# Rotated keys and queries kept in SBUF between two stages, and the extending rows mostly written by GpSimd

**Trace summary.** One profiled execution on the slowest core, in us unless ns is written; L12 is line 12 of the kernel. 1 busy time (PEld: TensorE's weight loads), 2 busy tenths in 40 slices (PEclk: granted clock), 3 DMA queues, 4 the chain that ended last, 5 costly groups with the idle time before them and its releaser, 6 DMA issues. The chain is left out here.

```text
span 1020.5 us, 16771 instructions; the slowest of 8 cores (1014.1 to 1020.5 us)
## 1 busy us (share of the span) xinstructions
PE 874.4 (86%) x6646; PEld 797.3 (78%) x6646; DVE 639.1 (63%) x1381; ACT 394.4 (39%) x731; POOL 118.4 (12%) x94
## 2 busy tenths in 40 slices
PE   5899998888167867778999989988999799999995
PEld 4799987878134435467888878987999799999995
DVE  5733686657375564766677787642868686666444
ACT  4423444244237233023333322323645464444441
POOL 4311132123111010000000000000000100000001
PEclk9999999999559888889999999995999989999998
DMA  6514232341701000111111110210565446655651
GB/s 155 146 41 156 101 110 108 112 137 53 177 28 29 13 16 24 43 31 30 30 30 30 29 30 22 74 70 21 186 185 167 144 146 185 182 186 168 198 176 42
DMA packets 60413, 97.26 MB, mean 95 GB/s; under 512 B 26864, under 2 KB 37680, under 8 KB 60208
## 3 DMA queue, kind: packets, MB, share of 16 engines
q1 hardware_dynamic: 60176, 95.67, 31.8%
q0 software_dynamic: 160, 0.52, 0.3%
HBM read 82.67 MB, written 13.50 MB: 94 GB/s over the span
## 5 line engine op out<-in xcount | busy, mean ns | idle before, releaser
L87 PE MATMUL fi_b<-fi_h_hi,fi_whi 128*128 128x256 f32 x480 | 139.8, 291 | 9.1 <-DVE fi_h_lo L2013 9.1
L87 PE MATMUL pr_u_ps<-pr_h_hi,pr_whi 128*128 128x258 f32 x456 | 134.6, 295 | 8.1 <-DVE pr_wlo L813 7.1
L87 PE MATMUL fi_b<-fi_h_hi,fi_wlo 128*128 128x256 f32 x480 | 137.9, 287 | 0.0
L87 PE MATMUL fi_b<-fi_h_lo,fi_whi 128*128 128x256 f32 x480 | 137.9, 287 | 0.0
L87 PE MATMUL pr_u_ps<-pr_h_lo,pr_whi 128*128 128x258 f32 x456 | 129.8, 285 | 0.0
L87 PE MATMUL pr_u_ps<-pr_h_hi,pr_wlo 128*128 128x258 f32 x456 | 129.6, 284 | 0.0
L2003 DVE TENSOR_TENSOR fi_wlo<-spare,fi_whi 128x1024 fp32r<-128x1024 f32 (+1 forms) x100 | 119.3, 1197 | 12.9 <-ACT fi_whi L1907 9.8
L1907 ACT ACTIVATE fi_whi<-spare 128x1024 fp32r<-128x1024 f32 (+1 forms) x100 | 103.2, 1034 | 27.7 <-PE fi_b L87 22.9
L87 PEld LDWEIGHTS fi_b<-fi_h_hi,fi_whi 128*128 128x128 f32 x480 | 94.3, 196 | 10.6 <-issue 5.8
L87 PEld LDWEIGHTS pr_u_ps<-pr_h_hi,pr_whi 128*128 128x128 f32 x456 | 87.3, 192 | 11.6 <-DVE pr_wlo L813 7.6
L87 PEld LDWEIGHTS fi_b<-fi_h_hi,fi_wlo 128*128 128x128 f32 x480 | 94.6, 197 | 0.0
(11 more groups left out here) (321 smaller groups left out, 1992.5 us busy)
## 6 DMA issues: line engine op xcount, KB each, us to landing
spare<-w_rest SPq DMA_DIRECT2D x92, 512.0 KB, 3.9
pr_w<-w_in SPq DMA_DIRECT2D x21, 512.0 KB, 4.8
uT<-branches SPq DMA_DIRECT2D x9, 512.0 KB, 3.1
pp_work<-xT SPq DMA_DIRECT2D x16, 258.0 KB, 4.3
blocks_a<-rf_abk SPq DMA_DIRECT2D x12, 256.0 KB, 2.4
spare<-w_rest SPq DMA_DIRECT2D x8, 384.0 KB, 3.9
blocks_a<-rw_abk SPq DMA_DIRECT2D x8, 256.0 KB, 2.4
rf_abk<-uT SPq DMA_DIRECT2D x14, 128.0 KB, 2.3
```

The source lines that it names most:

```text
L87: mm = pe.matmul(out, w[a](k), x[b](k), start=start and k == 0 and part == 0, stop=stop and k == kt - 1 and part == 2)
```

**Timings so far.**

| what | value |
|---|---|
| median of 3 runs | 1023.69 us (1021.29 to 1023.73) |
| the profiled execution's own time | 1022.28 us |
| its span, slowest core (5) | 1020.5 us |
| span of the 8 cores | 1014.1 to 1020.5 us |
| PE busy | 874.4 us (86%) |
| DVE busy | 639.1 us (63%) |
| ACT busy | 394.4 us (39%) |
| POOL busy | 118.4 us (12%) |
| HBM read, written | 82.67 MB, 13.50 MB |

**Task.**

```python
u = rms_norm(x, ln_mix_pre) @ w_in
q = rms_norm(q.reshape(b, n, 8, 64), q_gain)
k = rms_norm(k.reshape(b, n, 2, 64), k_gain)
q, k = apply_rope(q, cos, sin), apply_rope(k, cos, sin)
s = einsum('bqhgd,bkhd->bhgqk', q, k) * 64 ** -0.5
o = einsum('bhgqk,bkhd->bqhgd', softmax(s), v)
# RWKV branch: wd, ad, gd are low-rank inputs of decay, a and g
g = sigmoid(gd) @ g_up
```

**Modification.** Rotated keys are no longer stored to `uT` and loaded again: the last addition writes them to `k_att` in SBUF, and the keys of group 0 are read there. Rotated queries are written over the first 512 columns of `wd_s` and `ad_s`, once the last product of the preparation that reads them is done. Queries, and keys of group 1, are shifted by heads with DMAs from SBUF to SBUF. The steps of the rotation take other places in the common list. Of the 64 extending rows of each operand, all are set to zero by GpSimd and two are loaded; their low parts are made by GpSimd instead of VectorE. The first block no longer waits for its last stores; the second one does, ahead of the load of `gd`, which now comes after the loads of group 1.

```diff
 # project
-        K_DONE, Q_DONE = products_to(B_K) + 1, products_to(max(B_Q)) + 1
-        ROPE = {products_to(B_RV[0]): [("load", 0)]}
-        for u, n0 in enumerate((K_DONE, Q_DONE)):
-            for after, step in enumerate((("square",), ("sum",), ("root",), ("spread",), ("turn", 0), ("scale", 0), ("turn", 1), ("scale", 1),
-                                          ("rotate",), (), ("swap", 0), ("add", 0), ("swap", 1), ("add", 1), ("store",))):
...
+        K_AT, Q_AT, Q_OUT = products_to(B_K) + 1, products_to(B_K) + 14, START + 3 * BESIDE + 1
+        ROPE = {products_to(B_RV[0]): [("load", 0)], K_AT + 15: [("load", 1)]}
+        CHAIN = {0: ("square",), 2: ("sum",), 3: ("root",), 4: ("spread",), 6: ("turn", 0), 7: ("scale", 0), 8: ("turn", 1),
+                 9: ("scale", 1), 10: ("rotate",)}
+        LAST = {0: ("swap", 0), 1: ("add", 0), 2: ("swap", 1), 3: ("add", 1)}
+        for u, (n0, n1) in enumerate(((K_AT, K_AT + 11), (Q_AT, Q_OUT))):
...
-                for i in range(2):
-                    wait_stored(sp, max(b for b in STORED if b % 2 == i))
-                sp.wait_ge(rope.stored, 32)
                 sp.wait_ge(rstd_stored, 16)
 # Rope
-        if what == "store":
-            sp.wait_ge(self.added, self.PARTS * (u + 1))
-            sp.dma_start(self.uT[self.kept[u]], self.cos).then_inc(self.stored, 16)
...
+            if u:
+                self.q_free(dve)
+            dve.tensor_tensor(self.out[u](g[0]), self.bank[:, :], self.cos[:, t], ALU.add).then_inc(self.added, 1)
 # preparation
+    def lora_taken(eng):
+        eng.wait_ge(pe_prep.sem, pe_prep.value(NU - 1, "xa"))
 # attend_and_prepare, DMA issues
-                    sp.dma_start(kx[u][0:HD, :], uT[B_K][u * HD:(u + 1) * HD, :]).then_inc(heads_in[u], 16)
-                    for i in range(GH // 2):
-                        sp.dma_start(qx[u][0:HD, i * 2 * TB:(i + 1) * 2 * TB].rearrange("c (h n) -> c h n", h=2),
-                                     queries[:, u * GH // 2 + i, :, :]).then_inc(heads_in[u], 16)
-                    if u == 0:
+                    for t in range(2):
+                        sp.dma_start(qx[u][0:HD, :].rearrange("c (i h n) -> c i h n", h=2, n=TB)[:, :, t, :],
+                                     q_in[u][t * HD:(t + 1) * HD, :, :]).then_inc(heads_in[u], 16)
+                    if u:
+                        sp.dma_start(kx[u][0:HD, :], k_att[HD:P, :]).then_inc(heads_in[u], 16)
+                    else:
+                        sp.wait_ge(rows_clear, 2)
                         for tile, rows in ((qu_s, "q_rows"), (ku_s, "k_rows")):
-                            sp.dma_start(tile[HD:P, :], at[rows]).then_inc(rows_in, 16)
+                            sp.dma_start(tile[HD:FILLED, :], at[rows][0:FILLED - HD]).then_inc(rows_in, 16)
                         own.sync_start(sp)
-                        sp.dma_start(gd_s[:, :], uT[B_GD][:, PRE:N]).then_inc(lora_in, 16)
+                for i in range(2):
+                    sp.wait_ge(const.u_stored[i], stored_by(max(b for b in STORED if b % 2 == i)))
+                sp.dma_start(gd_s[:, :], uT[B_GD][:, PRE:N]).then_inc(lora_in, 16)
 # GpSimd
+                for tile in (qu_s, ku_s):
+                    pool.memset(tile[HD:P, :], 0.0).then_inc(rows_clear, 1)
+                pool.wait_ge(rows_in, 32)
+                for tile, rows in ((q_lo, qu_s), (k_lo, ku_s)):
+                    pool.tensor_scalar(tile[HD:P, :], rows[HD:P, :], 0.0, None, ALU.mult).then_inc(low_rows_set, 1)
+                pool.wait_ge(low_rows_set, 2)
 # VectorE
-                        for tile, rows, scale in ((q_hi, qu_s, 1.0), (k_hi, ku_s, 1.0), (q_lo, qu_s, 0.0), (k_lo, ku_s, 0.0)):
-                            ins = dve.tensor_scalar(tile[HD:P, :], rows[HD:P, :], scale, None, ALU.mult)
+                        for tile, rows in ((q_hi, qu_s), (k_hi, ku_s)):
+                            ins = dve.tensor_copy(tile[HD:P, :], rows[HD:P, :])
```

More of the change, by code:

```diff
@@ L156, in __init__ @@
         self.rkh, self.ka1 = a.sb("rkh", [P, PAIRS]), a.sb("ka1", [P, PAIRS])
+        self.u_stored = [a.ctx.enter_context(a.nc.semaphore(f"co_u_stored{i}")) for i in range(2)]
         self.rstd_own = a.nc.dram_tensor("rstd_own", [P, TB], F32, kind="Internal").ap()
@@ L169, with __init__ @@
 class Preparation:
-    def __init__(self, engines, sync_start, finished, PR, work):
+    def __init__(self, engines, sync_start, finished, lora_taken, PR, work):
         self.sync, self.pool, self.act, self.dve, self.pe = engines
-        self.sync_start, self.finished, self.PR, self.work = sync_start, finished, PR, work
+        self.sync_start, self.finished, self.lora_taken, self.PR, self.work = sync_start, finished, lora_taken, PR, work
 PIECES = 14
@@ L492, in finished, with stored_by, __init__ @@
             eng.wait_ge(s.sem, s.whole(NU))
-    return Preparation((sync_piece, pool_piece, act_piece, dve_piece, pe_piece), sync_start, finished, PR, work)
+    def lora_taken(eng):
+        eng.wait_ge(pe_prep.sem, pe_prep.value(NU - 1, "xa"))
+    return Preparation((sync_piece, pool_piece, act_piece, dve_piece, pe_piece), sync_start, finished, lora_taken, PR, work)
+STORED = [b for b in range(NB_IN) if b not in (B_WD, B_AD, B_K, *B_Q)]
+def stored_by(b):
+    return 16 * sum(i % 2 == b % 2 for i in STORED if i <= b)
 class Rope:
-    def __init__(self, a, sem, const, scaled, at, uT, k_att, bank):
-        self.const, self.at, self.uT, self.bank = const, at, uT, bank
+    def __init__(self, a, sem, const, scaled, at, bank, k_att, q_out, q_free):
+        self.const, self.at, self.bank, self.q_free = const, at, bank, q_free
+        self.out = (lambda g: k_att[:, self.half(g)], lambda g: q_out[g][:, 0:N // self.PARTS])
         room = scaled.spare[:, 2 * 3 * PRE:4 * 3 * PRE]
@@ L503, in __init__ @@
         self.swap = room[:, pair3 + 2 * N:pair3 + 2 * N + P]
-        self.x, self.kept = (k_att, self.q_s), (B_K, B_Q[0])
+        self.x = (k_att, self.q_s)
         self.rms, self.gains, self.eps = a.sb("rms", [P, CB * NB * 2]), a.sb("gains", [P, GROUPS]), a.sb("eps", [P, 1])
         (self.consts_in, self.eps_set, self.tables_in, self.squares, self.sums, self.roots, self.inverted, self.spread, self.turned,
-         self.normed, self.with_cos, self.with_sin, self.swapped, self.added, self.stored) = (sem(m) for m in (
+         self.normed, self.with_cos, self.with_sin, self.swapped, self.added) = (sem(m) for m in (
              "consts_in", "eps_set", "tables_in", "squares", "sums", "roots", "inverted", "spread", "turned", "normed", "with_cos",
-             "with_sin", "swapped", "added", "stored"))
+             "with_sin", "swapped", "added"))
     PARTS = 2
@@ L521, in sync_step @@
             else:
-                sp.wait_ge(self.stored, 16 * u)
+                sp.wait_ge(self.added, self.PARTS * u)
             for tile, src in ((self.cos, self.at["cos"]), (self.sin, self.at["sin"])):
                 sp.dma_start(tile, src[u]).then_inc(self.tables_in, 16)
-        if what == "store":
-            sp.wait_ge(self.added, self.PARTS * (u + 1))
-            sp.dma_start(self.uT[self.kept[u]], self.cos).then_inc(self.stored, 16)
     def pool_step(self, pool, what, u, *_):
@@ L568, in dve_step @@
             dve.wait_ge(self.swapped, self.PARTS * u + g[0] + 1)
-            dve.tensor_tensor(self.cos[:, t], self.cos[:, t], self.bank[:, :], ALU.add).then_inc(self.added, 1)
+            if u:
+                self.q_free(dve)
+            dve.tensor_tensor(self.out[u](g[0]), self.bank[:, :], self.cos[:, t], ALU.add).then_inc(self.added, 1)
     def pe_step(self, pe, what, u, *g):
@@ L633, in project @@
             sem(m) for m in ("product_done", "u_scaled", "neighbours", "middles", "mixed"))
-        tanh_done, z_stored = sem("tanh_done"), [sem(f"z_stored{i}") for i in range(2)]
+        tanh_done, z_stored = sem("tanh_done"), const.u_stored
         rstd_stored = sem("rstd_stored")
@@ L641, in project @@
         split_view = lambda tile: tile[:, :].rearrange("p (k n) -> p k n", k=KD)
-        rope = Rope(Arena(nc, ctx, "ro"), lambda name: ctx.enter_context(nc.semaphore("ro_" + name)), const, scaled, at, uT, k_att,
-                    a.ps("rope"))
+        rope = Rope(Arena(nc, ctx, "ro"), lambda name: ctx.enter_context(nc.semaphore("ro_" + name)), const, scaled, at,
+                    a.ps("rope"), k_att, (wd_s, ad_s), lambda eng: pre.lora_taken(eng))
         z_of = lambda b: {B_WD: wd_s, B_AD: ad_s, B_K: k_att, **dict.fromkeys(B_Q, rope.q_s)}.get(b)
-        STORED = [b for b in range(NB_IN) if z_of(b) is None]
         def z_tile(b):
@@ L654, in wait_stored @@
         def wait_stored(eng, b):
-            eng.wait_ge(z_stored[b % 2], 16 * sum(i % 2 == b % 2 for i in STORED if i <= b))
+            eng.wait_ge(z_stored[b % 2], stored_by(b))
         def wait_lora(pe):
@@ L670, in project @@
         AFTER = (0, 2, 2, 4, 5, 6, 7, 7, 8, 8, 8, 8, 8, 8)
```

(45 more changed lines are left out.)

**Outcome.** The edit saved 0.87% of the run time.

The changed kernel takes 1014.58 us (median of 5) where the kernel before takes 1023.12 us (median of 5). The ratio is 0.9913, with a 95% interval of 0.9892 to 0.9933: by it the kernel takes 8.9 us less, between 6.9 and 11.1. Two of the changed kernel's five executions, 1055.62 and 1077.10 us at a lower granted clock, were slow ones and stand outside the ratio, which so rests on three (1012.26, 1012.54 and 1014.58 us).

The account below looks back on a forecast made before the run. Loads, not an engine, were taken to bound the kernel where the change acts. Minus 7 us for arrivals, against up to 1 us for additions and about 1 for fills, was put at 6.5 us less: 1017.2 us, range 1012.5 to 1021.5.

Parts of the forecast that it names:

- The kernel is bound by loads there: Between projection and attention stage: loads, not an engine, bind; TensorE idles 23.33 us; gd and own keys set the steps.
- The block ends about 1.5 us sooner: End of the first block: freed from the last store, about 1.5 us of the gap to the next load goes.
- Half a MB of rows less in the full queue: Loads opening the second stage: half a MB of extending rows leaves the full queue, so gd has less traffic ahead.
- gd 6.5 us and own keys 7.5 us earlier: Start of the second stage: gd used near 269, 6.5 us earlier, own keys near 273, 7.5 us earlier; minus 7 us.
- Scores 10 us earlier: Start of the second stage: scores begin near 265.5, some 10 us earlier; only the first step can use it.
- Up to 1 us lost in the projection: Projection: additions wait for the last low-rank product, where TensorE already waits 4.22 us for ScalarE; up to 1 us lost.
- the way to the slower side: Projection's end: a waiting addition holds VectorE, TensorE loses about 8 us, gd gains hardly 4 us; 1027.5 us, slower 0.06.
- About 1 us for the two GpSimd fills: Start of the second stage: two GpSimd fills hold the DMA issues back, costing about 1 us.
- The sum: Whole kernel: minus 7 us for arrivals, against up to 1 us for additions and about 1 for fills; 6.5 us less.
- What arrivals gain is carried on: Second stage after the arrivals: VectorE is full, 9.93 of 10 us, so what the arrivals gain is kept.

**Why the prediction was right in time and wrong on the half megabyte.**

The forecast was 1017.2 us with a range of 1012.5 to 1021.5, faster; measured were 1014.58 us against 1023.12, ratio 0.9913 (0.9892 to 0.9933). Direction, place and order of size were right; it named 6.5 us where 8.9 came, and credited one transfer where a second one, which it did not name, did more.

The main cause of the gain: between the projection and the attention stage all engines follow one list of steps that waits for loads, first for the low-rank input gd and then for the own keys, and these loads came sooner, on the mean of the cores 5.5 and 7.5 us sooner counted from VectorE's last step of the projection. The first row of maxima over the scores, which closes the first third of that stage, followed them by 6.3 us. The largest part of that is where GpSimd issues 512 KB of validity columns, which nothing reads until 67 us into the stage: its new work (two fills, a wait, two multiplications) stands ahead of them and pushes their issue behind the arrival of gd. With these two DMAs issued early again and nothing else changed, gd came 4.6 us later, the first row 4.9 us later, and the kernel took 0.9989 of the time of before (0.9962 to 1.0015), so that 7.8 of the 8.9 us were gone.

The columns do not give all of that alone. Held back in the kernel before, with nothing else changed, they gave 2.4 us at the first row and 2.5 us of the time. Taken step by step, the first row stood at 51.1 us behind VectorE's last step of the projection in the kernel before; at 49.4 with keys and queries kept on chip and no wait for the stores, but with the 64 extending rows of each operand still loaded whole and the columns issued early; at 46.4 with the columns held back as well; and at 44.8 with only two of the 64 rows loaded as well, which is the changed kernel: 1.7, 3.0 and 1.6 us of the 6.3. How much is put down to the columns and how much to the rows depends on the order of these steps. The first row is also not the whole of it: from the third step to the fourth the time fell from 0.9956 (0.9941 to 0.9971) to 0.9913, by 4.4 us and not 1.6. Where the other 2.8 us lie was not found.

Step by step:

- "The kernel is bound by loads there, and gd and own keys, not the first scores, set the steps." Right. With the validity columns early the scores started as soon as in the changed kernel (7.7 against 7.3 us) and the first row was still 4.9 us late. With gd issued first the scores did not move, gd came 3.2 us earlier and the first row 2.7 us earlier. Over the ten kernels traced, these two and eight variants of them, the first row follows the sigmoid of gd by 34.7 to 36.3 us.
- "The block ends about 1.5 us sooner without the wait for the last stores." Right. With that wait put back into the changed kernel the first issue came 1.5 us later, gd 1.7 us and the first row 2.0 us later.
- "Half a MB of rows less in the full queue brings gd and the own keys forward." This is the step that failed. It credited the extending rows of the scores, and looked at one queue alone. Loading the rows whole while the columns stay late costs gd 1.7 us and the first row 1.6 us; with the columns early, small rows brought gd nothing (14.6 us against 14.4). The other half MB, the columns in GpSimd's own queue, was not named, and costs gd 4.6 us if issued early. Holding the columns back alone, in the kernel before, gave 3.2 us at gd and 0.9976 of its time (0.9963 to 0.9989).
- "gd 6.5 us and own keys 7.5 us earlier." Counted from the same zero, 5.5 and 7.5 us. The estimate came out near by luck: the columns, which it did not count, made up for what the rows did not give.
- "Scores 10 us earlier, of which only the first step has use." 9.0 us, and right in the second half too.
- "Up to 1 us lost in the projection to additions that wait for the last low-rank product." The wait is there: in core 4 of the changed kernel VectorE stood 4.22 us before the addition of queries at 227.66. No cost shows: the projection took 211.7 us against 213.2. This was the way to the slower side as well, 8 us lost at the projection's end, and it did not happen.
- "About 1 us for the two GpSimd fills that hold the DMA issues back." In core 4 it was about 0.5 us: the issues before the rows had ended at 261.38, the fills at 261.84, and the rows were issued at 261.87.
- The sum. Minus 7 us for the arrivals and up to 1 us each for the additions and the fills make 5 to 7 us less; the 6.5 us stated were a choice within that, not a result of it. With the measured terms it is 6.3 us at the first row, no cost of the additions, and 1.5 us less in the projection.
- "What arrivals gain is carried on, since VectorE is full from there." Right: 6.3 us at the first row of maxima, 6.9 us at the last scores.

The headline of the change, rotated keys and queries that never leave the chip, brings little by itself. With the extending rows changed alone (and the columns late by it), keys and queries through HBM and the wait for the stores in place, the first row stood at 46.4 us behind VectorE's last step of the projection; with all of the change but the removal of that wait it stood at 46.8. The times of these two, 0.9960 (0.9925 to 0.9994) and 0.9933 (0.9896 to 0.9970) of the kernel before, cannot be told apart. Keys from SBUF let ScalarE begin 0.8 us after that step, not 10.0, but the stage was not waiting for that, while gd moved to a place behind the loads of the second group of four heads. The projection's 1.5 us less may be the 1 MB of stores gone: the list alone, with stores and loads kept, left the projection at 212.8 us and the time at 1.0024 (0.9984 to 1.0065). Whether it is the stores or chance stays open, since the spread between cores is larger: the six kernels with the changed projection took 211.2 to 214.9 us for it, the three with the projection of before 212.8 to 213.6.

The sum by marks: 1.5 us in the projection and 6.3 us up to the first row make 7.8 of the 8.9 us; the rest is within the interval of 6.9 to 11.1.

**What to carry to other kernels.**

At the start of a stage list every transfer that any engine issues there, on every queue, with the time at which its data is needed, and hold back what is needed late until what is needed first has landed: here two DMAs of GpSimd, read some 67 us into the stage, held its first row of maxima back by 2.4 us in the kernel before and by 4.9 us in the changed one. A part of a change that puts instructions ahead of a DMA moves that DMA, and its effect has to be separated from the part that was meant. Cutting a load or a round trip through HBM is worth only what the latest arrival gains by it; by the marks, issuing that one arrival first was worth more (2.7 us at the first row) than making the rows small (1.6 us with the columns late), though the whole time, 0.9911 (0.9873 to 0.9949) against 0.9913, did not show it.

**What the runs showed of the hardware.**

- Two transfers of 256 KB from GpSimd's queue made a 128 KB load of the other queue land 9.2 us after its issue, not 4.6 (core 3, columns early and changed kernel). Half a MB (0.52 MB) at the 231 GB/s that the DMAs of core 5 of the kernel before moved from 270 to 280 us would be 2.3 us, an estimate, so their cost is twice that. With the columns under way, from 262 to 272 us, the same core moved 192 GB/s; that explains a part (2.7 us). Where the rest goes was not measured.
- A DMA of 128 KB from SBUF to SBUF with a shift by 64 partitions landed 2.4 us after its issue (`at_e<-y`).
- GpSimd's fill of 64x1024 took 0.92 us, but its multiplication of the same size into fp32r 3.27 and 3.75 us, where VectorE's of the kernel before took 0.69. The timeline of core 4 of the changed kernel:

```profile
260.00 1.84 POOL L1035 MEMSET rf_abk<- 64x1024 f32 x2 [1.41 <-POOLq L711]
...
263.86 3.27 POOL L1038 TENSOR_SCALAR at_q_lo<-rf_abk 64x1024 fp32r<-64x1024 f32 x1 [2.02 <-DMA rf_abk<-k_rows]
...
264.41 1.53 DVE L1081 CAST at_k_hi<-rf_abk 64x1024 fp32r<-64x1024 f32 x1
...
265.97 1.22 DVE L1092 TENSOR_TENSOR at_k_lo<-ring,at_k_hi 64x1024 fp32r<-64x1024 f32 x1
```

- VectorE's two copies both ran beside GpSimd's first multiplication: the one that began 0.06 us before it took 0.69 us, the one that began inside it 1.53 us. The two subtractions of VectorE behind them, with two inputs from SBUF, took 1.22 and 1.21 us in core 4, as in the kernel before, where GpSimd was idle. The Trainium skill, "SBUF — State Buffer", section "SBUF: two separate sides", describes a port pair shared by the two engines as a lock that an instruction of either, on VectorE's side one in a two-port mode or with two SBUF inputs, holds to its end while the other fully blocks. The trace shows one copy slowed, which ended at 265.94, before GpSimd's operation did (267.13 by its rough span), and a subtraction begun at 265.97 that was not slowed; the measurement stands. Why the second copy was slow was not tried.
- In the projection the changed kernel had a granted clock of 0.74 to 0.80 on all cores between 140 and 160 us, where the kernel before had 0.87 to 0.91, and the end came no later for it. It goes with the step list: the kernel before with the list alone changed had 0.74 to 0.83 there, and so had all kernels with the changed projection, while the two others with the list of before had 0.84 to 1.00. In core 0 of the changed kernel TensorE waited 3.64 us for VectorE before a product of the rotation at 145.75, and the clock was 0.50 (1.2 GHz, the lower of its two levels) from 145 to 150 us and 0.56 from 150 to 155; in core 0 of the kernel before it waited 1.64 us before 152.94, and the clock was 0.66 from 155 to 160 us and 1.00 in the next 5 us.
